# LayerNorm statistics by ScalarE accumulators, and one dependency buffer per subtile of the residual stream

### What is the reference?

```python
def layer_norm(x, g=None, b=None):
    mu = jnp.mean(xf, axis=-1, keepdims=True)
    var = jnp.mean(jnp.square(xf - mu), axis=-1, keepdims=True)
    y = (xf - mu) * lax.rsqrt(var + LN_EPS)
    ...
h = layer_norm(x) * (1.0 + sc1[:, None]) + sh1[:, None]
...                     # conv branch, pooling branch, gates, output projection -> mix
x = layer_norm(ALPHA * x + g1[:, None] * mix, ln1_g[l], ln1_b[l])
h = layer_norm(x) * (1.0 + sc2[:, None]) + sh2[:, None]
up = causal_dwconv(h @ w_up[l], w_dw_f[l], b_dw_f[l])
v, gt = jnp.split(up, 2, axis=-1)
f = (jax.nn.gelu(gt) * v) @ w_down[l]
x = layer_norm(ALPHA * x + g2[:, None] * f, ln2_g[l], ln2_b[l])
```

### What does the change do?

`ln_stats` takes a list of four buffers, one per subtile. For each subtile ScalarE makes two passes over the 1024 channels, Copy and Square, each with an accumulator that gives the row's sum; their full-width output goes into `xn` and is not used. A ScalarE operation scales the sums to means; two small VectorE operations make the variance as mean of squares less squared mean. Everything that reads or writes `xt` names its subtile's buffer; the tile's load and store name all four.

```diff
+    sums = sb("sums", [P, NSUB, 2])
...
-    def ln_stats(xt, src_buf):
+    def ln_stats(xt, xtbs):
         for s in range(NSUB):
-            for a in range(2):
-                sc.add("dve", lambda e, s=s, a=a: e.bn_stats(
-                    out=st[:, s, a, :], in_=xt[:, s, a * 512:(a + 1) * 512]),
-                    reads=[src_buf], writes=[buf("st")])
-            sc.add("dve", lambda e, s=s: e.bn_aggr(
-                out=mv[:, s, :], in_=st[:, s, :, :].rearrange("p a b -> p (a b)")),
-                reads=[buf("st")], writes=[buf("mv")])
+            sc.add("act", lambda e, s=s: e.activation(out=xn[:, s, :], in_=xt[:, s, :], func=AF.Copy,
+                                                       accum_out=sums[:, s, 0:1]),
+                   reads=[xtbs[s]], writes=[buf("xn"), buf("sums")])
+            sc.add("act", lambda e, s=s: e.activation(out=xn[:, s, :], in_=xt[:, s, :], func=AF.Square,
+                                                       accum_out=sums[:, s, 1:2]),
+                   reads=[xtbs[s]], writes=[buf("xn"), buf("sums")])
+        sc.add("act", lambda e: e.activation(out=mv[:, :, 0], in_=sums[:, :, 0], func=AF.Copy, scale=1.0 / D),
+               reads=[buf("sums")], writes=[buf("mv")])
+        sc.add("dve", lambda e: e.tensor_tensor(out=sd4[:, :], in0=mv[:, :, 0], in1=mv[:, :, 0], op=ALU.mult),
+               reads=[buf("mv")], writes=[buf("sd4")])
+        sc.add("dve", lambda e: e.scalar_tensor_tensor(
+            out=mv[:, :, 1], in0=sums[:, :, 1], scalar=1.0 / D, in1=sd4[:, :], op0=ALU.mult, op1=ALU.subtract),
+            reads=[buf("sums"), buf("sd4")], writes=[buf("mv")])
...
-        xtb = buf("xt%d" % (it % 2))
+        xtbs = [buf("xt%d_%d" % (it % 2, q)) for q in range(NSUB)]
...
-                    reads=[xtb, buf("scr%d" % (2 + h))], writes=[xtb])
+                    reads=[xtbs[s], buf("scr%d" % (2 + h))], writes=[xtbs[s]])
...
-            reads=[xtb], chan="o%d" % (it % 2))
+            reads=xtbs, chan="o%d" % (it % 2))
```

More of the change, by code:

```diff
@@ L365, in front_ln @@
         xt = xt_all[:, it % 2]
-        xtb = buf("xt%d" % (it % 2))
+        xtbs = [buf("xt%d_%d" % (it % 2, q)) for q in range(NSUB)]
         sc.add("sp", lambda e, t0=t0: e.dma_start(
             out=xt[:, :, :], in_=x_d[t0:t0 + T, :].rearrange("(s p) d -> p s d", p=P)),
-            writes=[xtb], chan="x%d" % (it % 2))
-        ln_stats(xt, xtb)
+            writes=xtbs, chan="x%d" % (it % 2))
+        ln_stats(xt, xtbs)
         for s in range(NSUB):
@@ L373, in front_ln @@
                 out=xn[:, s, :], in_=xt[:, s, :], func=AF.Identity, scale=rstd4[:, s:s + 1], bias=nb4[:, s:s + 1]),
-                reads=[xtb, buf("rstd4"), buf("nb4")], writes=[buf("xn")])
+                reads=[xtbs[s], buf("rstd4"), buf("nb4")], writes=[buf("xn")])
     def do_tile(it):
@@ L551, in do_tile @@
                 op0=ALU.subtract, op1=ALU.mult),
-                reads=[xtb, buf("mv"), buf("lnb")], writes=[xtb])
+                reads=[xtbs[s], buf("mv"), buf("lnb")], writes=[xtbs[s]])
             sc.add("dve", lambda e, s=s: e.scalar_tensor_tensor(
@@ L555, in do_tile @@
                 op0=ALU.mult, op1=ALU.add),
-                reads=[xtb, buf("rstd4"), buf("lnb")], writes=[xtb])
+                reads=[xtbs[s], buf("rstd4"), buf("lnb")], writes=[xtbs[s]])
         if it == 0:
             sc.add("pool", lambda e: e.memset(hT[:, :, 0:2], 0.0), writes=hT_bufs)
-        ln_stats(xt, xtb)
+        ln_stats(xt, xtbs)
         for s in range(NSUB):
```

### What does the profiler show before the change?

One profiled execution on the slowest core, in us unless ns is written; L12 is line 12 of the kernel. 1 busy time (PEld: TensorE's weight loads), 2 busy tenths in 40 slices (PEclk: granted clock), 3 DMA queues, 4 the chain that ended last, 5 costly groups with the idle time before them and its releaser, 6 DMA issues.

```text
span 3320.7 us, 24925 instructions; the slowest of 8 cores (3301.1 to 3320.7 us)
## 1 busy us (share of the span) xinstructions
PE 1976.0 (60%) x8479; PEld 859.5 (26%) x8648; DVE 1272.7 (38%) x1848; ACT 875.4 (26%) x1580; POOL 477.9 (14%) x731
## 2 busy tenths in 40 slices
PE   0113758866556746767456757668466657668554
PEld 0101323322222322323222322223122223223222
DVE  0010156424553155233653155332654154432653
ACT  6010215212440214212341224212341214302240
POOL 1100201102130102102120102202020111202020
PEclk7556879888888879888798879888797879888797
DMA  9998253323223123323223123222222223231222
GB/s 146 136 120 126 54 124 105 98 70 102 70 70 118 44 86 99 92 70 100 59 82 95 56 84 103 88 83 68 84 89 65 81 89 92 80 102 59 72 86 73
DMA packets 129738, 292.15 MB, mean 88 GB/s; under 512 B 14086, under 2 KB 14342, under 8 KB 127628
## 3 DMA queue, kind: packets, MB, share of 16 engines
q1 hardware_dynamic: 126828, 249.91, 24.5%
q0 software_dynamic: 2784, 40.64, 9.5%
HBM read 314.34 MB, written 43.52 MB: 108 GB/s over the span
## 4 chain that ended last, share of the span: by engine, by line
PE 34%; DVE 27%; ACT 10%; POOL 10%; issue 8%; DMA 5%; another core or an unknown queue 5%; SPq 0%; POOLq 0%; DVEq 0%; ACTq 0%
PE ps L358 10%; PE ps L633 10%; PE ps L415 6%; POOL sb_gT L574 6%; DVE sb_st L318 5%; ACT sb_scr L594 4%; DVE sb_scr L600 4%; DVE sb_scr L604 4%; PE ps L530 3%; DMA sb_ring<-wsc 2%; POOL sb_scr L466 2%; DMA sb_lnb<-lnv 2%; POOL sb_scr L609 2%; PE ps L498 2%
## 5 line engine op out<-in xcount | busy, mean ns | idle before, releaser
L358 PE MATMUL ps<-sb_hT,sb_ring 128*128 128x512 bf16 x4497 | 1076.4, 393 | 511.0 <-DMA sb_ring<-wsc 257.2
L358 PEld LDWEIGHTS ps<-sb_hT,sb_ring 128*128 128x128 bf16 x4608 | 449.8, 100 | 1136.4 <-DVE sb_scr L604 287.9
L600 DVE SCALAR_TENSOR_TENSOR sb_scr<-ps,sb_cols,sb_scr 128x511 f32<-128x511 f32 x352 | 262.3, 745 | 442.9 <-ACT sb_stash L597 442.9
L594 ACT ACTIVATE sb_scr<-ps,sb_cols 128x512 f32<-128x512 f32 x352 | 272.7, 775 | 481.0 <-POOL sb_gT L574 460.8
L338 PE MATMUL ps<-sb_identb,sb_xn 128*128 128x128 bf16 x512 | 64.1, 302 | 503.1 <-ACT sb_xn L561 312.7
L633 PE MATMUL ps<-sb_ring,sb_gT 128*128 128x512 bf16 x1377 | 319.9, 393 | 41.8 <-POOL sb_gT L574 22.8
L604 DVE SCALAR_TENSOR_TENSOR sb_scr<-ps,sb_cols,sb_scr 128x510 f32<-128x510 f32 x352 | 263.4, 748 | 12.4
L324 ACT ACTIVATE sb_sd<-sb_mv,sb_eps_t 128x4 f32<-128x4 f32 x32 | 9.5, 297 | 902.3 <-DVE sb_mv L321 902.3
L574 POOL TENSOR_TENSOR sb_gT<-sb_scr 128x512 bf16<-128x512 f32 x176 | 223.0, 1267 | 120.7 <-DVE sb_scr L604 118.6
L415 PE MATMUL ps<-sb_glu,sb_diag 128*128 128x512 bf16 x975 | 220.2, 381 | 1.0 <-issue 0.2
L609 POOL TENSOR_TENSOR sb_scr<-sb_scr,sb_carry 128x2 f32<-128x2 f32 x308 | 60.6, 197 | 1078.9 <-DVE sb_scr L604 1078.9
(11 more groups left out here) (84 smaller groups left out, 1468.5 us busy)
## 6 DMA issues: line engine op xcount, KB each, us to landing
sb_ring<-wsc SPq DMA_DIRECT2D x816, 256.0 KB, 2.6
wsc<-wstream POOLq DMA_DIRECT2D x34, 768.0 KB, 90.3
sb_xt<-x SPq DMA_DIRECT2D x8, 2048.0 KB, 9.3
out<-sb_xt SPq DMA_DIRECT2D x8, 2048.0 KB, 8.8
sb_gT<-wada POOLq DMA_DIRECT2D x6, 2048.0 KB, 22.7
sb_lnb<-lnv SPq DMA_DIRECT2D x4, 512.0 KB, 22.1
sb_wpw<-wpw POOLq DMA_DIRECT2D x1, 1024.0 KB, 14.6
sb_wpool<-wpool POOLq DMA_DIRECT2D x1, 256.0 KB, 15.5
```

Of the source, the lines that this page charges most:

```text
L358: sc.add("pe", lambda e, kc=kc: e.matmul(ps[:, b, :], lhsT=ring[:, slot, kc * P:(kc + 1) * P], rhs=hT[:, kc, rhs_lo:rhs_lo + T], start=(kc ...
L594: sc.add("act", lambda e, b=b, yi=yi, w2=w2, bb_=bb_: e.activation(out=scr[:, yi, 0:T], in_=ps[:, b, :], func=AF.Identity, scale=w2, bias= ...
L600: sc.add("dve", lambda e, b=b, yi=yi, w1=w1: e.scalar_tensor_tensor(out=scr[:, yi, 1:T], in0=ps[:, b, 0:T - 1], scalar=w1, in1=scr[:, yi, ...
```

### What were the times without the change?

| | before |
|---|---|
| median time | 3441.93 us (3440.2 to 3443.66, 2 runs) |
| profiled execution: its own time / span of its slowest core | 3322.58 / 3320.7 us |
| TensorE matmul busy | 1976.0 us (60%) |
| VectorE busy | 1272.7 us (38%) |
| ScalarE busy | 875.4 us (26%) |
| GpSimd busy | 477.9 us (14%) |
| mean granted TensorE clock | 0.825 |
| chain that ended last, by engine | PE 34%, DVE 27%, ACT 10%, POOL 10%, issue 8%, DMA 5% |

### What happened to the run time?

Faster: a run takes 2.3% less time than it did.

The changed kernel is faster: the ratio of its runs to those of the kernel before is 0.9773, 95% interval 0.9756 to 0.9791, which is about 75 us. The two runs that the prediction started from (3440.2 and 3443.66 us) turned out to be among the slowest of ten; runs of that length showed one die of the chip at a lower granted clock wherever the cores were listed, and the ratio leaves them out.

What follows compares the result with a forecast made beforehand. The prediction took a serial chain of waits, not a busy engine, as the bound. Savings of 78 us, less 15 in the FFN loop and 10 for accumulator readout, made 53 us less: 3388 us, range 3350 to 3430.

Steps and rivals of the forecast that it cites:

- a serial hand-over: In the two layer norms after the output projection TensorE stands still while VectorE and ScalarE wait on each other; 7.65 us.
- Savings of 3.0, 3.7 and 3.0 us per tile: In LN1, FFN opener and LN2, ScalarE follows VectorE subtile by subtile; 78 us less over eight tiles.
- The table load that comes to light: Twice per tile, in the norms: a 1283 ns ScalarE table load, hidden before, sticks out by an estimated 0.6 us.
- About 2 us lost per tile in the FFN loop: FFN-loop norm: 9.6 us of ScalarE passes replace VectorE's, started 1.6 us earlier, nothing overlapped; 15 us lost in seven tiles.
- Ten us for reading out the accumulators: ScalarE's accumulating passes: readout guessed at 0.1 us a pass, taking back another 10 us of the saving.
- that starting time: Whole kernel before the change: two timed runs, 3440.2 and 3443.66 us, from which the forecast took 53 us.
- The forecast of a change within 2% (0.70): Whole kernel: chance 0.70 of ending within 2% of the time before, against 0.27 faster and 0.03 slower.
- The feared case: Accumulating pass costs twice a plain one: ScalarE falls behind in every norm, FFN norm grows 9 us; about 3570 us.

### Why the kernel became faster, and where the prediction went wrong

The main cause: ScalarE takes the statistics of a subtile (128 rows) while VectorE is still writing the next one, so that two passes of 1.18 us stand behind the last write instead of VectorE's whole statistics of four subtiles, 6.8 us. The wait from VectorE's last write fell from 7.5 to 4.6 us in LN1, the norm behind the output projection (in all tiles but the first), from 7.7 to 3.85 in the norm that follows it and opens the FFN, and from 7.5 to 4.6 in LN2, the norm at the tile's end. TensorE stands still through the first two, and its idle stretch there fell from 40.2 to 33.2 us per tile. LN2 holds back the store and the weight loads behind it, and TensorE's idle stretch until those arrive fell from 23.0 to 20.1 us on average. LN2 alone on ScalarE, with the buffer split, brought the kernel to 0.9908 of the time before, the split alone to 0.9954.

It needs the split of the buffer and the move together: with the FFN-loop norm left on VectorE and the other three on ScalarE, the kernel took 0.9745 of the time before with one buffer per subtile, and 1.0248 with one buffer for all four, where the waits rose to 11.6, 10.9 and 11.7 us.

Point by point, against the prediction of 3388 us (53 us less):

- That a serial hand-over bounds these stretches, not a busy engine: right. VectorE's busy time fell by 198 us in the changed kernel, and by 193 in the kernel with all statistics on ScalarE but one buffer for the four subtiles, whose shortest run took 3429.22 us.
- Savings of 3.0, 3.7 and 3.0 us per tile in LN1, the FFN opener and LN2, by two passes of 1.2 us and 1.6 us of small operations behind the last write: right. Measured were 2.9, 3.8 and 2.9, and 6 us once in the first tile's LN1.
- The table load that comes to light, twice per tile: predicted 0.6 us. With it the Ln operation starts 1.31 us behind the scaling of the sums, without it 0.42, so it costs 0.9 us; the whole waits differ by 0.8 (4.62 and 3.85 us), because in LN1 the next operation is VectorE's own and follows 0.1 us sooner. The load itself takes 1283 ns in the trace. The Trainium skill's page "ScalarE: Activation LUTs", section "What ACT_TABLE_LOAD costs", gives the same 1283 ns, and the trace agrees; it also counts a drain that makes a switch 2.66 us, and there the trace differs: Ln starts 1.30 us after the load does.
- About 2 us lost per tile in the FFN loop, where there is no write to follow: right, 1.7 measured.
- Ten us for reading out the accumulators, 0.1 us a pass on top of the 1.2: this is the mis-sized term of the sum. Pass and readout together were put at 1.3 us, and passes with their readout follow each other every 1.18. The readout itself was guessed well: a pass with it starts 0.12 us behind the end of the pass before, a normalising pass, which waits for the one before as well, 0.03 us. It was the pass that had been put too long, 1.2 us for 1.06. Since the 1.2 us covered both, the term should have been 0 instead of 10 us, and the sum would have been 63 us less. The same page and section of the Trainium skill give 186 ns + 0.833 ns per element for a pass with immediate scale and bias, which makes an estimate of 1.04 us for 1024 elements; the trace has 1056 ns, and the readout's own record is 187 ns.
- Left out: the affine operations run closer when neighbouring subtiles no longer wait for each other (10.15 instead of 10.52 us per norm, 6 us in all), and some 11 us come back elsewhere, 6 of them between LN2's end and the next tile's gated products, where the ring loads stand behind the store. With these the traces differ by 63 us. Why that stretch grew (17.45 to 18.33 us) was not tested.
- The time itself, 3388: it was 53 us below 3441.93, and that starting time was the step that failed most. Ten runs of the kernel before have a median of 3338.18 us, and its profiled execution, known beforehand, took 3322.58; the 119 us between that and the two timed runs should have been read as a warning. Taken off 3322.58, the same 53 us would have given 3270, where 3254.18 was measured. The range of 3350 to 3430 was tied to the wrong start. The forecast of a change within 2% (0.70) does not depend on the start: 53 us are 1.5 to 1.6% of either, and 2.3% was measured. Without the ten us above the sum comes to the 63 us of the traces, 1.9%; why the timed runs show some 12 us more was not found.
- The feared case, an accumulating pass at twice a plain one, priced at 3570 us: it did not come. ScalarE needed 2.36 us per subtile, VectorE 2.65 in LN1 and LN2 and 2.52 in the FFN opener. The price does not follow from the prediction's own terms either: at 2.4 us a pass ScalarE would have ended 11.25 us behind the last write, 5 to 6 us more per norm than before and some 12 in the FFN loop, about 215 us in all, so about 3655 us.

The timed ratio stands for some 75 us and the traces for 63 to 65. Runs of the kernel before differ by more than that gap (3324.17 to 3345.02 us without the four highest); its cause stays open.

### What carries over to other kernels?

When a reduction stands behind its producer on the same engine, put it on another engine and let the dependencies be as fine as the producer's steps; then the slower engine can win, as long as its step is shorter than the producer's (here 2.36 against 2.65 and 2.52 us). Where there is no producer to follow, as in the FFN loop, the same move only costs. Before forecasting a time, see whether the profiled execution and the timed runs agree, and forecast a difference if they don't.

### What was not expected of the hardware?

A wait on VectorE's own previous operation cost about 0.1 us: with it the 128x1024 operations followed each other every 1.32 us, without it every 1.20, shorter than their own 1.28 us (the kernel with the split alone has both steps side by side). An accumulating pass over 128x1024 was cheaper than a normalising one of the same size, although it carries a readout with a record of its own, 187 ns: the steps are 1.18 and 1.27 us, the records of the passes 1.06 and 1.24. The normalising pass has two per-partition operands and no accumulator. Part of the readout is hidden, as it begins 0.09 us before the pass's record ends (1544.86 against 1544.95); the gap that remains to the next pass is 0.12 us, against 0.03 between normalising passes.
